# HGRN of x: decaying keys and queries in place on VectorE, joining keys on ScalarE, GpSimd taken out

## The diff under test

The keys of both directions and the queries of both directions lie in one tile `hx_x` of four parts. At each level one VectorE instruction multiplies 1024 elements in place by the product of the decays of the neighbouring block, and a second, shrinking instruction forms these products for the next level (`hx_ends`). ScalarE copies the two halves of the keys into one operand `hx_w`; the queries are read by TensorE in place by a strided access. GpSimd's list for this part is dropped, and its gate and low part go to VectorE; the reciprocal is done in two halves at two steps. The order of half slabs among the steps is another one, and one output slab instead of three is begun early.

```diff
-        HX_HALVES = [2, 2, 2, 2, 2, 2, 1, 1, 1, 1]
+        HX_HALVES = [2, 2, 1, 2, 1, 2, 2, 1, 2, 1]
         HX_LAST = 9
         HX_TAKEN_V, HX_TAKEN_A = 6, 3
-        HX_EARLY = {6: 0, 7: 1, 8: 2}
+        HX_EARLY = 3
+        KF_AT, QB_AT, QF_AT, KB_AT = (n * 2 * T for n in range(4))
...
+        def hx_sides(x, left, right, m):
+            full = x[:]
+            return bass.AP(tensor=full.tensor, offset=full.offset + left,
+                           ap=[full.ap[0], [2 * m, P // (2 * m)], [right - left + m, 2], [1, m]])
...
-            bank, wu, q = psum[4 + l % 2], hx_wu[l % 2], hx_kqk[pair % 2][:, 1, :, :]
-            pe.wait_ge(hx_wu_f, 10 * pair + l + 1)
+            bank, x = psum[4 + l % 2], hx_x[pair % 2]
+            pe.wait_ge(hx_made, 10 * pair + l + 1)
             if l == 0:
                 pe.wait_ge(*freed_by(hx_tile_of(pair, "q")))
-            else:
-                pe.wait_ge(hx_wu_b, 9 * pair + l)
+            elif l <= 7:
+                pe.wait_ge(hx_joined, 7 * pair + l)
             if 2 <= l <= 7:
                 pe.wait_ge(hx_taken_v, HX_TAKEN_V * pair + l - 1)
             if l == 8:
                 pe.wait_ge(hx_taken_a, HX_TAKEN_A * pair + 1)
             for n in range(2):
                 for c in range(TT):
-                    to = 1 - c if l == 8 else c
-                    u = q[:, n, c * P:(c + 1) * P] if l == 0 else wu[:, 1, n, to * P:(to + 1) * P]
-                    mm = pe.matmul(bank[:, (2 * n + c) * P:(2 * n + c + 1) * P], wu[:, 0, n, c * P:(c + 1) * P], u,
-                                   start=True, stop=True)
+                    at, tok = n * T + c * P, slice(c * P, (c + 1) * P)
+                    w = hx_w[l % 2][:, n, tok]
+                    if l == 0:
+                        u = hx_q[pair % 2][:, n, tok]
+                    elif l == 8:
+                        w = x[:, 3 if c else 0, n, tok]
+                        u = x[:, 1 if c else 2, n, (1 - c) * P:(2 - c) * P]
+                    else:
+                        m = STEPS[l - 1]
+                        u = hx_sides(x, QB_AT + at, QF_AT + at, m)
+                    mm = pe.matmul(bank[:, (2 * n + c) * P:(2 * n + c + 1) * P], w, u, start=True, stop=True)
             mm.then_inc(hx_scored, 1)
...
-                    if p == HG_PAIRS and step in HX_EARLY:
-                        hg_out_part_pe(pe, HX_EARLY[step], 0, KD - 2)
+                    if p == HG_PAIRS and step == 8:
+                        hg_out_part_pe(pe, 0, 0, KD - 2)
...
-            for j in range(len(HX_EARLY)):
+            for j in range(1, HX_EARLY):
+                hg_out_part_pe(pe, j, 0, KD - 2)
+            for j in range(HX_EARLY):
                 hg_out_part_pe(pe, j, KD - 2, KD)
-            for j in range(len(HX_EARLY), KD):
+            for j in range(HX_EARLY, KD):
                 hg_out_part_pe(pe, j, 0, KD)
...
         def hx_level_dve(dve, pair, l):
-            kqk, rp, wu = hx_kqk[pair % 2], hx_rp[pair % 2], hx_wu[l % 2]
+            x, e = hx_x[pair % 2], hx_e[pair % 2]
             if l == 0:
                 dve.wait_ge(f_ready, 2 * HG_HEADS + 4 * (pair + 1))
+                dve.wait_ge(*freed_by(hx_tile_of(pair, "q")))
                 if pair == 0:
                     dve.wait_ge(state_done, HG_HEADS)
                 else:
                     dve.wait_ge(hx_scored, 9 * pair)
-                dve.memset(rp[:, 0, :, :], 1.0).then_inc(hx_ones_f, 1)
-                dve.tensor_tensor(wu[:, 0, :, :], kqk[:, 0, :, :], kqk[:, 2, :, :], ALU.add).then_inc(hx_wu_f, 1)
+                dve.tensor_tensor(hx_w[0][:], x[:, 0, :, :], x[:, 3, :, :], ALU.add).then_inc(hx_made, 1)
+                dve.tensor_tensor(x[:, 1:3, :, :], hx_q[pair % 2][:].unsqueeze(1).to_broadcast([P, 2, 2, T]),
+                                  e[:, 1::-1, :, :], ALU.mult).then_inc(hx_made, 1)
                 return
             if l == 1:
-                dve.wait_ge(hx_ones_f, pair + 1)
-                dve.wait_ge(*freed_by(hx_tile_of(pair, "q")))
-                if pair:
-                    dve.wait_ge(hx_pv, pair)
-            else:
-                m = STEPS[l - 2]
-                near = two(rp, 0, SIZE + m, m)
-                dve.tensor_tensor(near, near, edges(rp, SIZE + 2 * m - 1, -m, m), ALU.mult).then_inc(hx_run_f, 1)
-                dve.wait_ge(hx_run_f, 8 * pair + l - 1)
-                dve.wait_ge(hx_scored, 9 * pair + l - 1)
-            if l == HX_LAST:
-                dve.tensor_tensor(wu[:, 0, :, :], kqk[:, 1, :, :], rp[:, 1, :, :], ALU.mult).then_inc(hx_wu_f, 1)
                 return
-            m = STEPS[l - 1]
-            dve.tensor_tensor(two(wu, 0, SIZE + m, m), two(kqk, 0, SIZE + m, m), two(rp, 0, SIZE + m, m), ALU.mult)\
-                .then_inc(hx_wu_f, 1)
...
+            m = STEPS[l - 2]
+            blocks = 4 * T // (2 * m)
+            full, ends_ = x[:], e[:] if m == 1 else hx_ends[:, 4 * T - 4 * T // (m // 2):4 * T]
+            out_ = bass.AP(tensor=full.tensor, offset=full.offset, ap=[full.ap[0], [4 * T + m, 2], [2 * m, blocks], [1, m]])
+            by = bass.AP(tensor=ends_.tensor, offset=ends_.offset + 1, ap=[ends_.ap[0], [-1, 2], [2, blocks], [0, m]])
+            dve.wait_ge(hx_scored, 9 * pair + l)
+            dve.wait_ge(hx_made, 10 * pair + l)
+            if m > 1:
+                dve.wait_ge(hx_ended, 7 * pair + l - 2)
+            dve.tensor_tensor(out_, out_, by, ALU.mult).then_inc(hx_made, 1)
+            if l < HX_LAST:
+                at = 4 * T - 4 * T // m
+                left, right = (bass.AP(tensor=ends_.tensor, offset=ends_.offset + k, ap=[ends_.ap[0], [2, blocks]])
+                               for k in range(2))
+                dve.tensor_tensor(hx_ends[:, at:at + blocks], left, right, ALU.mult).then_inc(hx_ended, 1)
...
+        def hx_inv_dve(dve, pair, n):
+            if n == 0:
+                dve.wait_ge(lin_rms, pair + 1)
+            dve.reciprocal(hx_inv[:, n, :], hx_root[:, n, :]).then_inc(hx_inverted, 1)
         def hx_out_dve(dve, pair):
-            dve.wait_ge(lin_rms, pair + 1)
-            if pair:
-                dve.wait_ge(lin_ready, pair)
-            dve.reciprocal(hx_inv, hx_root).then_inc(hx_inverted, 1)
-            dve.wait_ge(hx_inverted, pair + 1)
+            dve.wait_ge(hx_inverted, 2 * pair + 2)
             dve.scalar_tensor_tensor(hx_on, psum[SUMS][:].rearrange("p (n t) -> p n t", n=2), V("o_gain"), hx_inv,
                                      ALU.mult, ALU.mult).then_inc(lin_norm, 1)
-        def hx_gate(eng, pair):
-            eng.wait_ge(lin_norm, pair + 1)
-            eng.wait_ge(*freed_by(hx_tile_of(pair, "g")))
-            eng.tensor_tensor(hx_gated, hx_on, hx_g[pair % 2][:], ALU.mult).then_inc(lin_gated, 1)
-        def hx_out_lo(eng, pair):
-            eng.wait_ge(lin_hi, pair + 1)
-            eng.tensor_tensor(h_lo[:, 2 * pair:2 * pair + 2, :], hx_gated, h_hi[:, 2 * pair:2 * pair + 2, :], ALU.subtract)\
+        def hx_gate_dve(dve, pair):
+            dve.wait_ge(lin_norm, pair + 1)
+            dve.wait_ge(*freed_by(hx_tile_of(pair, "g")))
+            dve.tensor_tensor(hx_gated, hx_on, hx_g[pair % 2][:], ALU.mult).then_inc(lin_gated, 1)
+        def hx_lo_dve(dve, pair):
+            dve.wait_ge(lin_hi, pair + 1)
+            dve.tensor_tensor(h_lo[:, 2 * pair:2 * pair + 2, :], hx_gated, h_hi[:, 2 * pair:2 * pair + 2, :], ALU.subtract)\
...
+                    if p >= 2 and step in (2, 3):
+                        hx_inv_dve(dve, p - 2, step - 2)
+                    if p >= 2 and step == 4:
                         hx_out_dve(dve, p - 2)
+                    if p >= 2 and step == 5:
+                        hx_gate_dve(dve, p - 2)
+                    if p >= 2 and step == 7:
+                        hx_lo_dve(dve, p - 2)
...
+        def hx_join_act(act, pair, l):
+            m, x, w = STEPS[l - 1], hx_x[pair % 2][:], hx_w[l % 2][:]
+            if l == 1:
+                act.wait_ge(f_ready, 2 * HG_HEADS + 4 * (pair + 1))
+                if pair:
+                    act.wait_ge(hx_scored, 9 * pair)
+            else:
+                act.wait_ge(hx_made, 10 * pair + l + 1)
+                act.wait_ge(hx_scored, 9 * pair + l - 1)
+            blocks = 2 * T // (2 * m)
+            from_ = bass.AP(tensor=x.tensor, offset=x.offset + KF_AT, ap=[x.ap[0], [KB_AT + m, 2], [2 * m, blocks], [1, m]])
+            to = bass.AP(tensor=w.tensor, offset=w.offset, ap=[w.ap[0], [m, 2], [2 * m, blocks], [1, m]])
+            act.activation(to, from_, ACT.Copy).then_inc(hx_joined, 1)
         def hgx_act(act):
             for p in range(HG_PAIRS + 1):
                 for step, halves in enumerate(hx_fill(p)):
                     if p >= 2 and step == 0:
                         hx_square_act(act, p - 2)
+                    if p and 1 <= step <= 7:
+                        hx_join_act(act, p - 1, step)
...
-                    if p >= 2 and step == 4:
+                    if p >= 2 and step == 6:
...
```

(63 more changed lines are left out.)

## What the kernel has to compute

```python
def forget(fl):
    f = lb + (1.0 - lb) * jax.nn.sigmoid(fl.astype(jnp.float32))
    return (1.0 - f), jnp.log(f)               # key, log decay
...
def step(S, inp):                              # one chunk of tokens, forward
    qc, kc, gc, vc = inp
    b = jnp.cumsum(gc, axis=2)
    ...
    o_inter = jnp.einsum('bhck,bhkv->bhcv', qc * jnp.exp(b), S)
    diff = jnp.where(tri[:, :, None], b[:, :, :, None, :] - b[:, :, None, :, :], -jnp.inf)
    a = jnp.einsum('bhtk,bhsk,bhtsk->bhts', qc, kc, jnp.exp(diff))
    return S_new, o_inter + jnp.einsum('bhts,bhsv->bhtv', a, vc)
...
ox_f, _ = chunk_scan(qx, kxf, gxf, vx, sc_f, True)
ox_b, _ = chunk_scan(flip(qx), flip(kxb), flip(gxb), flip(vx), sc_b, True)
...
def readout(o, gate, h):
    o = rms_norm(o, o_gain).astype(h.dtype) * jax.nn.silu(gate).reshape(o.shape)
    return o.reshape(h.shape[0], h.shape[1], D_MODEL) @ w_out
...
yx = readout(ox_f + flip(ox_b), gx, hx)
```

## The kernel as it stood

| what | before |
|---|---|
| time of the profiled execution | 2710.22 us |
| its span | 2707.7 us |
| whole span, TensorE / VectorE / ScalarE / GpSimd busy | 2487.4 / 1783.5 / 1415.1 / 273.4 us |
| level 0 of the first pair to level 0 of the last pair on VectorE (start) | 966.1 to 1123.0 us |
| level 0 of the second pair on VectorE (start) | 1016.18 us |
| last pair: its last matmul group `L1490`, `L1493` starts | 1161.98 us |
| last readout, gate `L1655` starts, low part `L1659` starts | 1172.51, 1173.90 us |
| ScalarE for one forget slab: `L1696`, `L1698`, `L1700`, then `L454` | 0.383, 0.600, 0.417, 1.046 us |
| VectorE reciprocal `L1647`, 512 elements | 3.34 us |
| granted TensorE clock in 966 to 1166 us | 0.87 |

### Its profile

The page is one execution under the profiler, slowest core; times in us unless marked ns, Lnnn a source line. Parts: engine busy times, 40 slices in busy tenths (PEclk is TensorE's granted clock), DMA queues, the critical chain, the costliest instruction groups (busy, mean ns, idle before and its releaser), DMA issues.

```text
span 2707.7 us, 48920 instructions
## 1 busy us (share of the span) xinstructions
PE 2487.4 (92%) x19548; PEld 2337.1 (86%) x19548; DVE 1783.5 (66%) x2535; ACT 1415.1 (52%) x2257; POOL 273.4 (10%) x192
## 2 busy tenths in 40 slices
PE   5788998999999978679999979999999988998999
PEld 3565677999999977679999968989999987898999
DVE  6896655766766667867666564666666655466765
ACT  6455644665755744347555434455545543444553
POOL 2341000000001035620000000000000010000000
PEclk8898988999999998889999978999999998899999
DMA  7565422555555422225555521545555552245454
GB/s 292 202 242 178 141 77 85 180 186 216 188 191 183 172 94 82 74 75 191 202 201 196 208 94 64 173 161 174 199 202 190 198 202 78 86 150 177 172 199 142
DMA packets 114364, 441.08 MB, mean 163 GB/s; under 512 B 6832, under 2 KB 7856, under 8 KB 113712
## 3 DMA queue, kind: packets, MB, share of 16 engines
q1 hardware_dynamic: 114224, 439.15, 46.1%
HBM read 438.07 MB, written 1.05 MB: 162 GB/s over the span
## 4 chain that ended last, share of the span: by engine, by line
PE 78%; DVE 11%; ACT 5%; issue 4%; DMA 2%; POOL 1%; SPq 0%; ACTq 0%; DVEq 0%; POOLq 0%
PE bank L472 22%; PE bank L474 22%; PE bank L473 22%; PE bank L1198 2%; PE bank L1213 2%; DVE w_lo L463 2%; DVE rstd L1169 2%; DVE raw_lo L555 1%; ACT w_hi L454 1%; DMA raw<-in_ada 1%; PE bank L1200 1%; PE bank L1221 1%; PE bank L1473 1%; DVE hx_rp L1572 1%; PE bank L1888 1%
## 5 line engine op out<-in xcount | busy, mean ns | idle before, releaser
L463 DVE TENSOR_TENSOR w_lo<-raw,w_hi 128x1024 fp32r<-128x1024 f32 (+2 forms) x730 | 881.3, 1213 | 503.8 <-ACT w_hi L454 502.3
L472 PE MATMUL bank<-h_hi,w_hi 128*128 128x256 f32 x3808 | 1091.8, 287 | 43.7 <-DVE h_lo L729 15.1
L473 PE MATMUL bank<-h_lo,w_hi 128*128 128x256 f32 x3808 | 1069.8, 281 | 0.0
L474 PE MATMUL bank<-h_hi,w_lo 128*128 128x256 f32 x3808 | 1069.3, 281 | 0.0
L454 ACT ACTIVATE w_hi<-raw 128x1024 fp32r<-128x1024 f32 (+2 forms) x730 | 745.8, 1029 | 398.8 <-PE bank L474 397.3
L472 PEld LDWEIGHTS bank<-h_hi,w_hi 128*128 128x128 f32 x3808 | 732.5, 192 | 56.7 <-issue 29.3
L473 PEld LDWEIGHTS bank<-h_lo,w_hi 128*128 128x128 f32 x3808 | 734.1, 193 | 1.7 <-issue 0.7
L474 PEld LDWEIGHTS bank<-h_hi,w_lo 128*128 128x128 f32 x3808 | 732.9, 192 | 0.0
L472 PE MATMUL bank<-act_hi,w_hi 128*128 128x256 f32 x1232 | 340.4, 276 | 0.0
L474 PE MATMUL bank<-act_hi,w_lo 128*128 128x256 f32 x1232 | 340.1, 276 | 0.0
L473 PE MATMUL bank<-act_lo,w_hi 128*128 128x256 f32 x1232 | 340.1, 276 | 0.0
(11 more groups left out here) (283 smaller groups left out, 3316.2 us busy)
## 6 DMA issues: line engine op xcount, KB each, us to landing
raw<-in_b_up SPq DMA_DIRECT2D x88, 1024.0 KB, 4.7
raw<-in_up SPq DMA_DIRECT2D x66, 1024.0 KB, 4.7
raw<-in_ada SPq DMA_DIRECT2D x48, 1024.0 KB, 4.9
raw<-in_b_down SPq DMA_DIRECT2D x48, 1024.0 KB, 4.7
raw<-in_down SPq DMA_DIRECT2D x36, 1024.0 KB, 4.7
raw<-in_hg_x SPq DMA_DIRECT2D x16, 1024.0 KB, 4.7
raw<-in_b_gla SPq DMA_DIRECT2D x16, 1024.0 KB, 4.8
raw<-in_b_ga SPq DMA_DIRECT2D x16, 1024.0 KB, 4.7
```

The lines of the kernel that those rows point to most:

```text
L463: dve.tensor_tensor(w_lo[k % RING][:, 0:width], raw[p % RAW][:, place, 0:width], w_hi[k % RING][:, 0:width], ALU.subtract).then_inc(lo_rea ...
L472: pe.matmul(out_ap, a_hi, b_hi, start=start, stop=False)
L473: pe.matmul(out_ap, a_hi, b_lo, start=False, stop=False)
L474: return pe.matmul(out_ap, a_lo, b_hi, start=False, stop=stop)
```

## Expected

It took VectorE's load and, in slab-finishing steps, a 5.5 us loop through ScalarE as the bounds. Gains of 2.5 + 2 x 2.4 + 7 = 14 us, raised to 18 us, gave 2694 us, range 2674 to 2707.

## On the chip

The kernel needs nearly the same time, 0.43% less.

The changed kernel took 2700.66 us (median of five runs, 2699.03 to 2701.54) against 2712.33 us before (five runs beside it): a ratio of 0.9957, with a 95% interval of 0.9946 to 0.9969. That is 11.7 us faster. In the profiled executions the span fell from 2707.7 to 2697.6 us.

The account below looks back on a forecast made before the run.

Parts of the forecast that it names:

- the work saved on VectorE would not reach the end: Scoring of the four head pairs: a loop through ScalarE takes 5.5 us per slab-finishing step, against about 5.3 us before.
- The middle pairs: Second and third head pair of the scoring stretch: 51 us each against 53.4 before, a gain of 2.4 us each.
- The first pair: First head pair of the scoring stretch, without readout: 47.5 us against 50 before, a gain of 2.5 us.
- the last pair: Fourth head pair, with few slabs: a step costs 1.25 + 0.6 + 1.1 us and hops, so it loses about 7 us.
- The 4 us added for less contention on the high splits and a fuller TensorE: Scoring stretch: an extra gain that raises the summed 14 us to 18 us.
- The load of VectorE: VectorE's work in the scoring stretch: falls from about 38 to 34 us per pair.
- The two output parts moved behind the last pair: Last readout: the two hg_out parts moved there fit into its idle 9 us.
- The rival, strided operands: Loop through ScalarE takes 6.5 us; middle pairs lose 4 to 5 us each, kernel 2718 us; chance of slower 0.10.
- If the loop bound nowhere: Case for the scoring stretch without a binding loop through ScalarE: a pair costs about 42 us, the kernel 2672 us.

## Looking back

### Why the prediction was right, and where it was not

The measured cause, outright. The kernel became 11.7 us faster because VectorE's work per level shrank and no longer ran beside GpSimd's: two products of 512 elements, 1.2 us each, became one decay of 1024 elements in 1.22 us for both directions, and VectorE's work in the two middle pairs fell from 81.4 to 62.2 us. That GpSimd's work was on the path is shown by the kernel before with GpSimd's level products left out, which took 2687.5 us against 2708.8; VectorE's same products there took 47.1 us instead of 78.1. The new order of the half slabs had no part in it: with the old order put back, the changed kernel took 2700.4 us.

The kernel did not become faster than that because the decay stands, in VectorE's list, behind the low split of a weight slab (VectorE's part of splitting a weight into a high and a low part), which waits for ScalarE's high split. With nothing altered but this low split made one step later, behind the next decay, the changed kernel took 2664.8 us instead of 2700.7, 36 us less. Part of that loss is older than the change: the same edit took the kernel before from 2708.8 to 2693.7 us, 15.1 us less. With the low split late in both, the change is worth about 32 us instead of 11.7, so about 20 us of the saved work were given back to a wait that grew with the change. The trace puts the growth on ScalarE's join, its copy of the key halves into one operand: it starts when the decay ends, and the evacuation of a slab that was long finished and the high split stand behind it. No run moved the join alone, so its share is read from the trace and not measured.

The forecast was 2694 us, 18 us faster; the kernel took 2700.7 us.

- That the work saved on VectorE would not reach the end, because a step that finishes a forget-gate slab runs decay, join, evacuation, high split, low split, next decay: right. It was put at 5.5 us, and the trace has 5.36 us for a step where this loop alone binds. Other steps were longer, 6.73, 6.87 and 5.88 us: in the first a table load of 1.28 us stood in ScalarE's list ahead of the evacuation, in the second the slab itself came late, as its 24 half-slab matmuls ran at the half clock, and in the third the high part of a readout stood in ScalarE's list as well. The prediction had none of these three.
- The middle pairs were put at 51 us against 53.4, and measured 51.4. Right, and by the loop, though the four steps that finish forget-gate slabs took 24.8 us together (6.73, 5.36, 6.87 and 5.88) and not 22, so the other steps of a pair must have been shorter than they were walked.
- The first pair was to gain 2.5 us and gained 4.8 (50.1 to 45.3). The direction was right, and the term was about half of what was measured.
- **The step that failed is the last pair.** It was to become about 7 us shorter, with a level of decay 1.25, join 0.6 and score 1.1 us. It became 1.3 us longer, 39.0 to 40.3. The term that was mis-sized is the score, which takes 1.1 us only at the full clock: in steps 4 to 7 of the last pair TensorE idles 2.03 us before each score and is granted the half clock, the score takes 2.05 us and a level 4.07. With twelve extra matmuls per level in these steps the score took 1.13 us, the pair 35.8 us and the kernel 2694.2 us. The trace of the kernel before showed it already: the scores of steps 2 to 5 of its last pair took 2.07 to 2.08 us, and only those of steps 6 to 8, each behind 18 matmuls of an early output part, took 1.05. The prediction carried the duration of the full clock into all of them, and the change takes two of these three parts away. The long scores stand for 4.5 of the 8.3 us by which this pair was off. The other 3.8 us are not broken down; they lie in part in the 18.8 us from level 0 to the third decay, which the extra matmuls left as they were.
- The 4 us added for less contention on the high splits and a fuller TensorE have no row behind them: a high split took 1046 ns before and 1045 ns after, and TensorE's granted clock over the stretch went only from 0.87 to 0.88. What became faster without GpSimd was VectorE's low split, 1524 to 1226 ns. Sum by the traces: 0.8 + 4.8 + 2 x 2.0 - 1.3 = 8.3 us to the last readout, and about 1.8 us behind it, in place of 14 and 4. That the forecast came within 7 us of the measured time owes something to luck: the last pair alone was off by 8.3 us, and the first pair made up 2.3 us of it.
- The load of VectorE was put at 38 us falling to 34 per pair; over the middle pairs it was 40.7 (81.43 us in two) falling to 31.1 (62.22 in two). The saving was underestimated, which did little harm, since the load did not bind in the changed kernel.
- The two output parts moved behind the last pair were to fit into its readout: right, the readout took 11.9 us in both kernels, and the next phase's first output tile came 1.8 us behind the start of its low part instead of 2.4. That they would be missing inside the last pair, where TensorE then idles, was put at nothing.
- The rival, strided operands that would make the loop 6.5 us long: it did not happen. A decay took 1.16 to 1.23 us at every level, a join 0.63 to 0.70 us, and a score group 1.05 us at the full clock. Its price of 2718 us does not follow from its own terms either: 1 us more in each of the four steps that finish a forget-gate slab makes 51 us into 55, which is 1.6 us above the 53.4 of before, not 4 to 5.
- If the loop bound nowhere, a pair was to cost 42 us and the kernel 2672 us. With the low split one step later it was 40.4 us and 2664.8 us.

What stays open: the join's share of the growth of the wait, what the two output parts alone were worth in the last pair, and how the gain divides between fewer instructions and no collision with GpSimd. The run that kept GpSimd busy beside the changed kernel took 2700.6 us, but its products ran mostly beside instructions that kept their time, so it does not rebuild the old collision. The 21.3 us that the kernel before gained without GpSimd's products may hold more than the slowing, since that run also waits for none of them.

### What to carry to other kernels

Where two engines each show a long wait for the other, walk one period through both lists in program order: a piece that is not urgent (here the split of a weight slab that is needed four slabs later) may stand ahead of the urgent one, and moving it behind was worth more here (36 us in the changed kernel, 15.1 us in the kernel before) than the rewriting of the arithmetic as delivered (11.7 us). Work taken off a full engine is worth only what the next limit leaves, so price the loop that the new hand-over makes before the work that it saves. And look up in the trace what matmuls that stand alone between waits take (here 2.05 us at the half clock, against 1.05), and before moving other work out of such a stretch, ask what it did for the clock.

### What the runs showed of the hardware that was not expected

More work made a stretch shorter: 48 extra matmuls in the last pair raised the granted clock from 0.79 to 1.00 and took 6.3 us off the kernel. And what GpSimd costs VectorE depends on the kind of the instruction: take-outs from PSUM (730 ns) and reciprocals (1733 ns) kept their time beside 105 us of GpSimd products, while a 512-element product of two SBUF tensors took 750 ns where GpSimd was nearly idle and 1228 to 1493 ns where it multiplied as well.
